# A hybrid decoder trunk on eight cores: x of the first half loaded ahead of every weight

**Profile.** One profiled execution on the slowest core, in us unless ns is written; L12 is line 12 of the kernel. 1 busy time (PEld: TensorE's weight loads), 2 busy tenths in 40 slices (PEclk: granted clock), 3 DMA queues, 4 the chain that ended last, 5 costly groups with the idle time before them and its releaser, 6 DMA issues.

```text
span 2393.9 us, 43720 instructions; the slowest of 8 cores (2390.4 to 2393.9 us)
## 1 busy us (share of the span) xinstructions
PE 2319.7 (97%) x14172; PEld 1292.8 (54%) x14172; DVE 1641.6 (69%) x3315; ACT 838.6 (35%) x1564; POOL 100.3 (4%) x191
## 2 busy tenths in 40 slices
PE   2999999999999999999999999999999999999996
PEld 0444446666644445666654444566664444466663
DVE  3776677866757667776676667776676756767776
ACT  2343333433334323343233333343333432334331
POOL 0000000000000000000000000000000000000000
PEclk7999999999999999999999999999999999999998
DMA  9764575654555355565444546455444433444452
GB/s 229 148 126 76 89 123 93 89 98 83 87 97 87 71 89 99 95 104 85 83 86 83 95 80 114 75 91 99 87 82 82 76 72 71 93 86 68 96 106 72
DMA packets 54412, 225.56 MB, mean 94 GB/s; under 512 B 14960, under 2 KB 22000, under 8 KB 30896
## 3 DMA queue, kind: packets, MB, share of 16 engines
q0 software_dynamic: 26928, 192.43, 47.7%
q1 hardware_dynamic: 27264, 30.35, 4.3%
HBM read 405.14 MB, written 12.00 MB: 174 GB/s over the span
## 4 chain that ended last, share of the span: by engine, by line
PE 93%; DVE 3%; DMA 2%; SPq 1%; issue 1%; ACT 0%; DVEq 0%; ACTq 0%; POOLq 0%
PE bk L525 64%; PE bk L677 13%; PE bk L695 9%; PE bk L577 5%; DMA sb_xT<-xp 1%; PE side L539 1%; SPq L1271 1%; PE bk L626 1%; PE bk L640 1%; DVE sb_xT L918 0%; DMA sb_slot<-wa 0%; DVE sb_nwb L868 0%; DVE sb_rstd L869 0%; DVE sb_nwb L867 0%; ACT sb_hT L740 0%
## 5 line engine op out<-in xcount | busy, mean ns | idle before, releaser
L525 PE MATMUL bk<-sb_hT,sb_slot 128*128 128x512 bf16 (+2 forms) x8960 | 1658.6, 338 | 1.3 <-DVE sb_tmp L873 0.7
L525 PEld LDWEIGHTS bk<-sb_hT,sb_slot 128*128 128x128 bf16 x8960 | 872.7, 98 | 687.7 <-issue 5.8
L831 ACT ACTIVATE sb_tmp<-bk 128x512 f32<-128x512 f32 (+2 forms) x480 | 247.2, 515 | 694.4 <-PE bk L525 631.1
L1159 DVE SCALAR_TENSOR_TENSOR sb_tmp<-sb_tmp,bk 128x512 f32<-128x512 f32 (+2 forms) x480 | 277.4, 583 | 298.4 <-PE bk L677 256.6
L695 PE MATMUL bk<-sb_mg,sb_slot 128*128 128x512 bf16 (+2 forms) x1280 | 228.7, 341 | 0.0
L695 PEld LDWEIGHTS bk<-sb_mg,sb_slot 128*128 128x128 bf16 x1280 | 126.4, 99 | 100.0
L1252 POOL DMA_DIRECT2D sb_slot<-wm x160 | 85.7, 536 | 1950.0 <-PE bk L525 1403.0
L785 ACT ACTIVATE sb_tmp<-sb_zbuf,sb_colsT 128x512 f32<-128x512 f32 (+2 forms) x80 | 58.2, 728 | 231.8 <-DVE sb_zbuf L1018 231.8
L677 PE MATMUL bk<-sb_yA,sb_slot 128*128 128x384 bf16 (+2 forms) x640 | 137.8, 338 | 0.0
L677 PE MATMUL bk<-sb_yB,sb_slot 128*128 128x384 bf16 (+2 forms) x640 | 137.8, 338 | 0.0
L677 PE MATMUL bk<-sb_yC,sb_slot 128*128 128x384 bf16 (+2 forms) x640 | 137.8, 338 | 0.0
(11 more groups left out here) (122 smaller groups left out, 1639.4 us busy)
## 6 DMA issues: line engine op xcount, KB each, us to landing
sb_slot<-wm POOLq DMA_DIRECT2D x160, 1024.0 KB, 10.3
sb_slot<-wa POOLq DMA_DIRECT2D x22, 1024.0 KB, 9.4
sb_xT<-xp SPq DMA_DIRECT2D x2, 2048.0 KB, 29.5
sb_xT<-wa SPq DMA_DIRECT2D x2, 2048.0 KB, 32.3
yp<-sb_xT SPq DMA_DIRECT2D x4, 1024.0 KB, 10.8
sb_xT<-xp SPq DMA_DIRECT2D x2, 1536.0 KB, 28.8
yp<-sb_xT SPq DMA_DIRECT2D x4, 768.0 KB, 3.5
sb_lnv<-lnv SPq DMA_DIRECT2D x8, 256.0 KB, 13.2
```

What stands on the lines that cost most here:

```text
L525: ins = e.matmul(bk, weights(kc), self.hT[:, kc, c0:c0 + wd], start=kc == 0, stop=kc == KC - 1)
L831: e.activation(out=gt[:, 0:n], in_=got("bank", "p_gt", *k)[:, 0:n], func=AF.Tanh, scale=0.5).then_inc(S["gt"], 1)
L1159: e.scalar_tensor_tensor(out=gt[:, 0:n], in0=gt[:, 0:n], scalar=1.0, in1=got("bank", "p_br", *k)[:, 0:n], op0=ALU.add, op1=ALU.mult).then_ ...
```

**Timings so far.**

- median of 3 runs: 2396.91 us (2395.53 to 2398.87)
- profiled execution, its own time: 2395.63 us
- its span (slowest core), all cores: 2393.9 us, 2390.4 to 2393.9 us
- TensorE busy: 2319.7 us (97%)
- VectorE, ScalarE, GpSimd busy: 1641.6, 838.6, 100.3 us
- longest shares of the chain that ended last: line 525 64%, line 677 13%, line 695 9%, line 577 5%, load of x 2%

**Task.**

```python
def _rmsnorm(x, g):
    y = x * rsqrt(mean(x * x, axis=-1) + EPS)
    return y * g

def _layer(x, c, ...):
    mod = silu(c) @ w_ada + b_ada                 # 1024 -> 3072, one vector for each sequence
    shift, scale, gate = split(mod, 3)
    h = _rmsnorm(x, norm_g) * (1 + scale) + shift
    p = h @ w_in                                  # 1024 -> 7680, split into 12 parts
    ...                                           # conv, spatial gate and pooling branches
    x = x + gate * (merged @ w_out)
```

**Modification.** SyncE issues both tiles of x first, then modulation tiles 2 and 3. GpSimd waits for all of this x before its first weight load. TensorE sums the squares of tile 0 and tile 1 first, then takes modulation tiles 0, 1, 2, 3. ScalarE squares both tiles ahead of its share of the copies. VectorE computes both tiles' inverse roots ahead of the modulation. The wait of the first projection weight (V) for modulation tile 3 stays.

```diff
--- before.py
+++ after.py
@@ -151,14 +151,12 @@
 
     def steps(self):
         self.mark("scb")
-        self.ada(0, 0)
         self.sums(0, 0, 0, "side")
-        self.marks(("wqa", "wqd"), 2)
-        self.ada(0, 2)
-        self.ada(0, 1)
-        self.marks(("wqa", "wqd"), 3)
-        self.ada(0, 3)
         self.sums(0, 0, 1, "side")
+        for t in range(4):
+            if t >= 2:
+                self.marks(("wqa", "wqd"), t)
+            self.ada(0, t)
         for kc in range(KC):
             self.tmp("hx", (0, 0, 0, kc), ("h", 0, 0, 0, KC - 1))
             self.mark("hx", 0, 0, 0, kc)
@@ -548,14 +546,12 @@
                 e.matmul(bk[:, 0:n], self.ones[:, :], got("sq", "sq", l, h, ti, kc)[:, 0:n],
                          start=kc == 0, stop=kc == KC - 1).then_inc(S["p_sq"], 1)
 
-        e.wait_ge(*at("scb"))
-        ada(0, 0)
         e.wait_ge(S["ones_set"], 1)
         mean_square(0, 0, 0, range(KC), "side")
-        ada(0, 2)
-        ada(0, 1)
-        ada(0, 3)
         mean_square(0, 0, 1, range(KC), "side")
+        e.wait_ge(*at("scb"))
+        for t in range(4):
+            ada(0, t)
 
         for l in range(nl):
             for h in range(2):
@@ -742,13 +738,12 @@
 
         e.wait_ge(S["cc_in"], 16)
         e.activation(out=self.rings["tmp"][1][:, 0:KC * N1], in_=self.rings["tmp"][0][:, 0:KC * N1], func=AF.Tanh, scale=0.5).then_inc(S["c_tanh"], 1)
-        for kc in range(KC):
-            square(0, 0, 0, kc)
+        for ti in range(2):
+            for kc in range(KC):
+                square(0, 0, ti, kc)
         for t in (2, 3):
             e.wait_ge(S["wq_in%d" % t], 16)
             e.activation(out=self.wq[t - 2][:, 0:2048].rearrange("p (a b) -> p a b", a=2), in_=self.xT[:, 4 * t - 8:4 * t - 6, HALF:SEQ], func=AF.Copy).then_inc(S["wqa"], 1)
-        for kc in range(KC):
-            square(0, 0, 1, kc)
         e.wait_ge(*at("mod", 0, 1))
         e.wait_ge(S["d_mod"], 1)
         for kc in range(4, KC):
@@ -949,23 +944,23 @@
         e.wait_ge(S["cols_in"], 16)
         e.tensor_scalar(out=self.bah[:, :, :], in0=self.colsT[:, O_BA:O_BA + L * 24].rearrange("p (l c) -> p l c", l=L)[:, :, 16:24], scalar1=0.5, scalar2=None, op0=ALU.mult)
         step(e.tensor_tensor(out=self.pbs[:, :], in0=self.colsT[:, O_PB:O_PB + 16], in1=self.colsT[:, O_PS:O_PS + 16], op=ALU.mult), "d_start")
-        modulation(0, 0)
         for piece in range(3):
             root(0, 0, 0, "side", piece)
         for kc in range(KC):
             t = tile("tmp", "hx", 0, 0, 0, kc)
             e.tensor_tensor(out=t[:, :], in0=self.xT[:, kc, 0:512], in1=self.rstd[:, 0:512], op=ALU.mult).then_inc(S["hx"], 1)
+        for piece in range(3):
+            root(0, 0, 1, "side", piece)
+        modulation(0, 0)
+        modulation(0, 1)
         for t in (2, 3):
             e.wait_ge(S["wq_in%d" % t], 16)
             e.tensor_copy(out=self.wq[t - 2][:, 2048:4096].rearrange("p (a b) -> p a b", a=2), in_=self.xT[:, 4 * t - 6:4 * t - 4, HALF:SEQ]).then_inc(S["wqd"], 1)
-            modulation(0, 2 if t == 2 else 1)
-        modulation(0, 3)
+            modulation(0, t)
         for kc in range(4):
             e.wait_ge(*at("hx", 0, 0, 0, kc))
             e.tensor_scalar(out=self.hT[:, kc, 0:512], in0=got("tmp", "hx", 0, 0, 0, kc)[:, :], scalar1=self.gsP[:, kc:kc + 1], scalar2=self.modT[:, 0, kc, 0:1],
                             op0=ALU.mult, op1=ALU.add).then_inc(S["h"], 1)
-        for piece in range(3):
-            root(0, 0, 1, "side", piece)
         for kc in range(KC):
             scaled(0, 0, 1, kc)
 
@@ -1246,6 +1241,8 @@
         for k, f in sorted(self.P.fill.items(), key=lambda kv: kv[1]):
             if f >= NSLOT:
                 e.wait_ge(*self.at(*self.P.fill_end[f - NSLOT]))
+            if k == ("a", 0, 0):
+                e.wait_ge(S["x_in1"], 16)
             if k == ("m", 0, 0, T_V):
                 e.wait_ge(S["wq_in3"], 16)
             src = d["wa"][k[1], k[2], :, :] if k[0] == "a" else d["wm"][k[1], k[3], :, :]
@@ -1266,10 +1263,10 @@
         yp = d["yp"].rearrange("k p t -> p k t")
         e.dma_start(out=self.rings["tmp"][0][:, 0:KC * N1].rearrange("p (a b) -> p a b", a=KC), in_=d["cc"][:, :, :]).then_inc(S["cc_in"], 16)
         e.dma_start(out=self.colsT[:, :], in_=d["cols"][:, :]).then_inc(S["cols_in"], 16)
-        e.dma_start(out=self.xT[:, :, 0:512], in_=xp[:, :, 0:512]).then_inc(S["x_in0"], 16)
+        for ti in range(2):
+            e.dma_start(out=self.xT[:, :, 512 * ti:512 * ti + 512], in_=xp[:, :, 512 * ti:512 * ti + 512]).then_inc(S["x_in%d" % ti], 16)
         for t in (2, 3):
             e.dma_start(out=self.xT[:, 4 * t - 8:4 * t - 4, HALF:SEQ], in_=d["wa"][0, t, :, :].rearrange("p (a b) -> p a b", a=4)).then_inc(S["wq_in%d" % t], 16)
-        e.dma_start(out=self.xT[:, :, 512:1024], in_=xp[:, :, 512:1024]).then_inc(S["x_in1"], 16)
         e.dma_start(out=self.mask[:, :], in_=d["mask"][:, :]).then_inc(S["mask_in"], 16)
         e.dma_start(out=self.ident[:, :], in_=d["ident"][:, :]).then_inc(S["ident_in"], 16)
         for l in range(self.nl):
```

**Predicted.** TensorE's in-order work bounds the kernel, so only its start moves: 9.5 us sooner, 10.4 with the stop, less about 0.5 for the clock; 2396.9 - 10 = 2387 us, 8 times in 10 between 2383 and 2392.

**After the run.** New time over old: 0.9978, so close to no change.

The changed kernel takes 2391.05 us (median), against 2396.91 us before; the ratio is 0.9978, 95% interval 0.9968 to 0.9987, so it is faster by 0.13 to 0.32%. The profiled execution took 2390.75 us (2395.63 before), its slowest core spans 2388.8 us (2393.9), and the cores lie between 2385.4 and 2388.8 us (2390.4 to 2393.9). The medians differ by 5.9 us, but they count two executions before and one after that took hundreds of us longer (in the latter the cores of one die show a granted clock of 0.82 against 0.99 on the other); without such executions, which every ratio here leaves out, the medians are 2395.76 and 2390.99 us, 4.8 us apart. The ratio stands for 5.3 us (3.1 to 7.7), and the two profiled executions differ by 4.9 us, so the gain is about 5 us.

What follows compares the result with a forecast made beforehand.

Steps and rivals of the forecast that it cites:

- The direction: Whole kernel: faster, from 2396.9 to 2387 us; chances given were faster 0.88, same 0.09, slower 0.03.
- the place: Only the start can change, before TensorE's first projection at 61.06 us; everything later keeps its distance from TensorE.
- the new bound: At the start, the first projection weights land last, near 51.5 us, after the first tile's h at 48.5 us.
- the last modulation tile: Loads at the start: x, cast tiles and uncast tiles counted from 2.5 us, the last landing near 41.5 us (38.2 before).
- the stop of 0.9 us: TensorE's pause in the first projection for the second tile's h goes, since that h is ready by about 54 us.
- both things the first projection waits for: Before TensorE's first projection at 61.06 us: both waits hang on x's second tile, whose load ends at 53.8 us.
- ScalarE's copy of the last modulation tile: On the path to the first tile's h: the cast of that tile on ScalarE, 1.91 us after its landing.
- V's load: First projection weights: asked for at 41.5 us, 8.7 us transfer beside small loads plus about 1.5 latency, landing near 51.5.
- the clock: After an emptier start TensorE's clock stays low a little longer, taking about 0.5 us off the gain.
- the terms for h: After the landing at 41.5 us: cast 1.91, small matmuls 1.0, modulation 0.8, h 2.9 us, given as 48.5 us.
- The strongest way to the other side: Cast loads asked for together share engines; first projection weights land near 61 us, with colder clock 2399 us; slower 0.03.

**Why the prediction was right in sign and too large.**

It said 2387 us, a gain of 10, and the kernel went from 2396.91 to 2391.05 us, a gain of 5.9 by the medians and of about 5 by the ratio (0.9978, 95% interval 0.9968 to 0.9987). The direction, the place and the new bound were right; the size was not.

**The main cause.** The kernel got faster because x's second tile is there at 20 us instead of 50 to 54 (by core): its squares no longer stand in front of the first tile's h on ScalarE, and its root and h no longer stop V in the middle. The changed start ends instead in the load of V's first weights, which GpSimd asks for only when the last modulation tile has landed (45.3 us) and which lands at 56.4. Two runs show this bound from both sides: with h made 2.9 us later the time stayed at 2390.8 us, and with only half of V's weights loaded V started 3.7 us sooner and the kernel took 2387.2 us. The gain on the slowest core, term by term: V starts 4.4 us sooner (61.06 to 56.62), where 9.5 was forecast; the stop of 0.9 us for the second tile is gone, as forecast; V is shorter by another 0.6 us, where the forecast took off 0.5; and what follows V takes 0.8 us more, where the forecast had nothing. Together 5.1 us of the span.

**Right: the wait that ended last before.** The claim was that both things the first projection waits for hang on x's second tile. The chain after shows neither, and the stop in the middle of V is gone.

**Right: the new bound.** The claim was that V's weights, not h, would end last, by 3 us (51.5 against 48.5). They do, by 3.7 us (56.4 against 52.65). The path to h was another one than claimed, though. It was to run through ScalarE's copy of the last modulation tile; it ran through VectorE, which takes the modulation in order and could begin its copy of that tile only at 46.4 us, 1.6 us after the landing.

**Wrong, the larger part: the last modulation tile.** I added up x, casts and uncast tiles at full rate from 2.5 us on and had it land near 41.5 us; it landed at 44.8. The same sum fails on the kernel before: with one tile of x in place of two it gives 35.3 us, and the tile had landed at 38.2, 2.9 us later. What the sum lacks is the start. x, 4.19 MB, had been given 12.5 us and was there after 17.5, at 20.0 us. In 2 to 16 us the queue moved 3.56 MB, 255 GB/s and not 336; but from 12 to 16 us it moved 331 GB/s, and in the first 3.5 us only 127 GB/s, over half of that the small loads ahead of x. By 20 us 0.77 MB had moved that was not x's, which is 2.3 us at 336 GB/s. It was no fault of leaving the casting queue empty: with the casts started at once the last tile landed at the same 44.85 us. The sound estimate starts from a landing that was measured: this tile landed at 38.2 us before, and the change puts 2.1 MB more in front of it, 6.2 us at 336 GB/s, which gives 44.4.

**Wrong, the smaller part: V's load.** I allowed 10 us from the request to the landing, 8.7 of them transfer beside small loads; it took 11.1. The transfer itself was faster than that and as sized for a queue alone: 1.00 MB in 49 to 56 us is 143 GB/s, 7.3 us for the load. The other 3.8 us I had at 1.5, a term that no row stood behind: the load was asked for at 45.3 us, no packet of it moved before 47.6, and only 0.16 MB did by 49. Together the request, 3.8 us late, and the load, 1.1 us long, make V start 5.1 us later than predicted (56.6 against 51.5); the 0.2 us left lie between the landing and the first matmul. The additions were also off by a little: the terms for h come to 48.1 us and not 48.5, those for V's weights to 51.7 and not 51.5.

**Wrong, with little weight: the clock.** I charged 0.5 us for a longer time at the low clock. The granted clock of the stretches was 0.50 in 61 to 66 us and 0.92 in 66 to 72 before, 0.54 in 57 to 62 after; from this V ran at 1.2 GHz for about its first 5.9 us before and 5.0 after. So this term had the wrong sign, and V's own running time fell by 0.6 us (9.97 and 7.07 before, 16.42 after).

**Not seen, and partly luck: unequal cores.** The page and the trace of before were those of the slowest core, whose V started at 61.06 us; the median of the eight was 58.07. After, they are 56.62 and 56.29. By the medians V starts only 1.8 us sooner, ends 3.75 us sooner, and the spans shrink by 3.8 us; the rest of the 5.1 us on the slowest core is that it stands out less. This is no accident of one execution: the slowest core is 3.2 us behind the median core in the kernel before, 1.6 in the changed one, 3.0 with the new order of work under the old loads, and 0.6 to 2.0 in the kernels that load x's second tile ahead of modulation tiles 2 and 3 (medians over executions). So the distance goes with the late load of x. The prediction had no term for it, and the measured time lies inside its range by less than 1 us. Had the kernel gained only what its median core did, it would stand near 2393 us, outside. Why the cores of the kernel before differed by 3.8 us in the landing of x (50.0 to 53.8) was not tried.

**The strongest way to the other side did not occur.** The fear was that several cast loads asked for together would share the engines and all land near 61 us. They land one after the other: V at 56.4 us, the next, asked for 0.5 us later, at about 63. Where sharing does bite is between the queues: with V's wait for the last modulation tile taken out, the uncast tile landed at 58.4 us instead of 44.8, and the kernel took 2398.2 us.

**Neither half of the change is a gain.** With the new loads under the old order of work the kernel took 2400.2 us (ratio to before 1.0014), with the new order of work under the old loads 2409.7 (1.0054), with both 2391.05 (0.9978). Here each order of work was good or bad only for the order in which its data landed.

**What to carry to other kernels.**

To predict when a load lands after a reordering, start from its measured landing and add or take away the bytes that moved ahead of it; do not sum transfers at full rate from zero. A sum of that kind should first be tried on the kernel before: here it would have missed the known landing by 2.9 us. Ask, for each wait that a change removes, which load is then last, when it is asked for, and whether a wait for another load holds back its request; of the 11.1 us of V's load, 3.8 were not transfer. And look at all cores before taking a gap from the slowest one's trace.

**What the runs showed of the hardware that was not expected.**

Two queues with work do not share the engines by bytes. With V's wait for the last modulation tile taken out, their packets came in equal numbers (254 and 255 in 31 to 45 us; 332 and 330 in the next 13 us), and since a packet of the casting queue held an engine 0.68 us and one of the plain queue 0.22 us, the plain queue got 24.7% of the time and 74 GB/s, where it had 336 GB/s alone in the kernel before. The kernel before shows the same at its start: in 8 to 17 us 167 packets of casts and 171 of x, and x, in packets of 2 KB, got 0.35 MB, 39 GB/s. A load without a cast that is wanted soon should thus not run beside queued casts: lifting one wait cost 7.2 us in this way.
